# Single tiles behind each norm, another order of the last taps, a moved table load, and means subtracted on TensorE

**Profile.** The page is one execution under the profiler, slowest core; times in us unless marked ns, Lnnn a source line. Parts: engine busy times, 40 slices in busy tenths (PEclk is TensorE's granted clock), DMA queues, the critical chain, the costliest instruction groups (busy, mean ns, idle before and its releaser), DMA issues.

```text
span 1621.4 us, 30943 instructions
## 1 busy us (share of the span) xinstructions
PE 1568.0 (97%) x12430; PEld 1489.0 (92%) x12430; DVE 790.1 (49%) x1185; ACT 591.5 (36%) x872; POOL 249.6 (15%) x272
## 2 busy tenths in 40 slices
PE   6999999999999999999999999999999989999996
PEld 5999999988798999999888999999997789999996
DVE  3433335565487434344654434345557684444444
ACT  3433333342155333333343433333346444333332
POOL 1100002240334000012230000002252051000121
PEclk9999999999999999999999999999999999999998
DMA  9545456469972554556417555556556723333441
GB/s 367 179 158 191 171 205 240 154 227 280 293 299 87 189 178 170 191 195 226 156 53 248 184 190 172 180 196 245 191 206 239 270 92 129 122 126 120 139 143 39
DMA packets 86747, 301.65 MB, mean 186 GB/s; under 512 B 10784, under 2 KB 14160, under 8 KB 85328
## 3 DMA queue, kind: packets, MB, share of 16 engines
q1 hardware_dynamic: 83296, 294.09, 52.3%
q10 hardware_dynamic: 3360, 6.26, 1.4%
HBM read 283.31 MB, written 6.32 MB: 179 GB/s over the span
## 4 chain that ended last, share of the span: by engine, by line
PE 88%; DVE 5%; ACT 2%; issue 2%; DMA 2%; POOL 1%; SPq 1%; ACTq 0%; DVEq 0%; POOLq 0%
PE bank L1462 71%; PE bank L1470 6%; PE bank L1499 3%; PE bank L1690 2%; PE bank L1630 2%; DMA land<-ADA 1%; DVE z L1061 1%; DVE z L1054 1%; PE bank L1779 1%; DVE hL L1152 1%; DVE wL L1019 1%; PE bank L1748 1%; PE bank L1726 0%; DMA taps<-cw_d 0%; ACT wH L763 0%
## 5 line engine op out<-in xcount | busy, mean ns | idle before, releaser
L763 ACT ACTIVATE wH<-raw 128x1024 fp32r<-128x1024 f32 x328 | 346.0, 1058 | 506.3 <-PE bank L1462 466.5
L1462 PE MATMUL bank<-hH,wH 128*128 128x384 f32 x1496 | 504.6, 337 | 0.9 <-DVE wL L1019 0.9
L1462 PE MATMUL bank<-hH,wL 128*128 128x384 f32 x1496 | 500.3, 334 | 0.0
L1019 DVE TENSOR_TENSOR wL<-raw,wH 128x1024 fp32r<-128x1024 f32 x328 | 415.0, 1291 | 174.5 <-ACT wH L763 171.5
L1462 PE MATMUL bank<-hL,wH 128*128 128x384 f32 x1496 | 499.8, 334 | 0.0
L1462 PEld LDWEIGHTS bank<-hH,wH 128*128 128x128 f32 x1496 | 280.8, 188 | 8.1 <-issue 7.3
L1462 PEld LDWEIGHTS bank<-hL,wH 128*128 128x128 f32 x1496 | 280.9, 188 | 0.4
L1462 PEld LDWEIGHTS bank<-hH,wL 128*128 128x128 f32 x1496 | 280.8, 188 | 0.0
L1197 DVE TENSOR_TENSOR tmp<-sg,bank 128x384 f32<-128x384 f32 x88 | 48.8, 554 | 444.2 <-PE bank L1462 423.0
L1462 PE MATMUL bank<-hidH,wH 128*128 128x384 f32 x704 | 237.4, 337 | 0.0
L1462 PE MATMUL bank<-hidH,wL 128*128 128x384 f32 x704 | 235.3, 334 | 0.0
(11 more groups left out here) (209 smaller groups left out, 1517.2 us busy)
## 6 DMA issues: line engine op xcount, KB each, us to landing
raw<-W SPq DMA_DIRECT2D x328, 512.0 KB, 3.8
araw<-ADA SPq DMA_DIRECT2D x88, 512.0 KB, 6.2
land<-ADA SPq DMA_DIRECT2D x16, 512.0 KB, 15.2
gapE<-ADA SPq DMA_DIRECT2D x16, 512.0 KB, 4.1
KTb<-kt_d SPq DMA_DIRECT2D x8, 1024.0 KB, 7.2
Vb<-v_d SPq DMA_DIRECT2D x8, 1024.0 KB, 5.2
gapH<-ADA SPq DMA_DIRECT2D x12, 512.0 KB, 6.2
gapL<-ADA SPq DMA_DIRECT2D x12, 512.0 KB, 5.0
```

The lines of the kernel that those rows point to most:

```text
L763: a.activation(wH[:, slot, :], raw[:, slot, :], ACT.Copy).then_inc(w_hi, 1)
L1019: v.tensor_tensor(wL[:, slot, :], raw[:, slot, :], wH[:, slot, :].bitcast(F32), ALU.subtract)\
L1462: op = mm(out, tile_w(w, slot, k), m[:, k0 + k, :], start=start and k == 0 and q == 0, stop=stop and k == nk - 1 and q == 2)
```

**Timings so far.**

| What | Value |
|---|---|
| median time of three executions | 1627.47 us |
| the profiled execution's own time | 1623.21 us |
| its span in the trace | 1621.4 us |
| TensorE matmul busy | 1568.0 us, 97% |
| VectorE busy | 790.1 us, 49% |
| ScalarE busy | 591.5 us, 36% |
| GpSimd busy | 249.6 us, 15% |
| share of TensorE in the chain that ended last | 88% |
| granted TensorE clock, mean | 0.995 |

**Task.**

```python
def _layer_norm(x, g, b):
    mu = jnp.mean(x, axis=-1, keepdims=True)
    var = jnp.mean(jnp.square(x - mu), axis=-1, keepdims=True)
    return (x - mu) * lax.rsqrt(var + LN_EPS) * g + b

def _modulate(x, shift, scale):
    return x * (1 + scale[:, None, :]) + shift[:, None, :]

# per layer, c_act = silu(c); shift, scale, gate from c_act @ w_ada + b_ada
h  = _modulate(x, shift[0], scale[0])
x  = _layer_norm(ALPHA * x + 0.5 * gate[0] * ((silu(h @ w_gate) * (h @ w_up)) @ w_down), ...)
h  = _modulate(x, shift[1], scale[1])
mix = conv_module(h)        # layer 0: pw1, GLU, depthwise conv of 31 taps, layer norm, silu, pw2
mix = fox_attention(h)      # layer 1: q, shared k and v, forget bias, softmax, w_o
x  = _layer_norm(ALPHA * x + gate[1] * mix, ...)
h  = _modulate(x, shift[2], scale[2])
x  = _layer_norm(ALPHA * x + 0.5 * gate[2] * swiglu(h), ...)
```

**Change tried.** Behind the norms, all helpers that went by parts of 1, 1, 2, 2 and 2 tiles go by single tiles (the start of the program keeps its parts), and `lead` waits for each tile. The order on VectorE is mean, `rest` of two tiles before, scale. The last taps are loaded by SyncE, ahead of three modulation pieces, and no longer by ScalarE. The ScalarE table for the square root is loaded one refill earlier in the projections. In norm 2 the sums of tile 6 are formed on TensorE and not on GpSimd. In the last norm, TensorE puts each of the tiles 3 to 7 into a PSUM bank with an identity matmul and adds the negative mean with another, and VectorE only scales them; ScalarE's last step goes by single tiles.

```diff
-PARTS = ((0, 1), (1, 1), (2, 2), (4, 2), (6, 2))
+START_PARTS = ((0, 1), (1, 1), (2, 2), (4, 2), (6, 2))
+PARTS = tuple((k, 1) for k in range(D // P))
...
+        LAST_MEANS, LAST_BANKS = 3, (0, 1, 2, 3, 7)
+        SUMMED = [KT - 1 if n == 2 else KT for n in range(7)]
...
-            for s, kq in ((0, 2), (0, 3), (1, 0), (1, 1), (1, 2), (1, 3)):
+            for s, kq in ((0, 2), (0, 3), (1, 0)):
                 piece(B_CONV_GAP[s], kq)
+            sp.wait_ge(cv_mm, KT - 2)
+            load_taps(sp, KT - 1)
+            for kq in range(1, 4):
+                piece(B_CONV_GAP[1], kq)
             sp.wait_ge(cv_mm, KT - 1)
...
-                for k in range(1, KT - 1):
+                for k in range(1, SUMMED[n] - 1):
                     add_tile(n, k)
                     add_square(n, k)
...
-                for k0, nk in PARTS:
+                for k0, nk in PARTS if mi else START_PARTS:
...
                 a.activation(mS[:], MEAN[:, 0:T], ACT.Copy).then_inc(ms_done, 1)
+                if n == 6:
+                    a.activation(cS[:], MEAN[:, 0:T], ACT.Copy, scale=-1.0).then_inc(ms_done, 1)
...
             square(1, KT - 4)
-            act.wait_ge(cv_mm, KT - 2)
-            load_taps(act, KT - 1)
             square(1, KT - 3)
...
+                    if d == KT - 1:
+                        a.preload_act_table(ACT.Sqrt)
                     refill(u + RING + d, d % RING)
...
-                a.preload_act_table(ACT.Sqrt)
                 square(n_ln, KT - 1)
...
-                act.wait_ge(zn_done, KT * 6 + max(k + 1, 2 * (k // 2) + 2 if k > 1 else 0))
+                act.wait_ge(zn_done, KT * 6 + k + 1)
...
                     rest(*h, 0, 1)
-                mean_out(2, 2)
-                scaled(2, 2)
-                if h:
+                    mean_out(2, 1)
+                    scaled(2, 1)
+                    mean_out(3, 1)
                     rest(*h, 1, 1)
-                mean_out(4, 2)
-                scaled(4, 2)
-                if h:
-                    rest(*h, 2, 2)
-                mean_out(6, 2)
-                if h:
-                    rest(*h, 4, 2)
-                scaled(6, 2)
-                if h:
-                    rest(*h, 6, 2)
+                    scaled(3, 1)
+                    for k in range(4, KT):
+                        mean_out(k, 1)
+                        rest(*h, k - 2, 1)
+                        scaled(k, 1)
+                    rest(*h, KT - 2, 1)
+                    rest(*h, KT - 1, 1)
+                else:
+                    mean_out(2, 1)
+                    scaled(2, 1)
+                    for k in range(LAST_MEANS, KT):
+                        dve.wait_ge(c_mm, 7 + k - LAST_MEANS + 1)
+                        v.tensor_tensor(z[:, k, :], bank[LAST_BANKS[k - LAST_MEANS]][:, 0:T], rstd[:], ALU.mult)\
+                            .then_inc(zn_done, 1)
...
-                    if k < 2:
+                    if k < 2 or ready:
                         pe.wait_ge(hl_done, KT * ready + k + 1)
...
+                for k in range(SUMMED[n] - 1, KT - 1):
+                    pe.wait_ge(z_ready, 2 + KT * n + k + 1)
+                    mm(MEAN[:, 0:T], ones, z[:, k, :], start=False, stop=False)
+                    pe.wait_ge(sq_done, KT * n + k + 1)
+                    mm(VAR[:, 0:T], ones, sqb[:, k % 2], start=False, stop=False)
...
+            def last_tile(k):
+                mm(bank[LAST_BANKS[k - LAST_MEANS]][:, 0:T], ident, z[:, k, :], start=True, stop=False)
+
+            def last_mean(k):
+                mm(bank[LAST_BANKS[k - LAST_MEANS]][:, 0:T], ident, cS[:], start=False, stop=True).then_inc(c_mm, 1)
+
+            last_tile(LAST_MEANS)
+            last_tile(LAST_MEANS + 1)
+            pe.wait_ge(ms_done, 8)
+            last_mean(LAST_MEANS)
+            last_mean(LAST_MEANS + 1)
+            for k in range(LAST_MEANS + 2, KT):
+                last_tile(k)
+                last_mean(k)
```

**Outcome.** The kernel now needs 1.1% less time.

The kernel after takes 1608.1 us (median of four, 1607.79 to 1610.58) against 1625.51 us for the kernel before on the same chip: a ratio of 0.9894, 95% interval 0.9871 to 0.9917, 17.4 us.

What follows compares the result with a forecast made beforehand. TensorE, busy for 97% of the span, was taken to bound the kernel. Gains of 10 (low halves), 2 (taps), 2.2 (end), 0.5 (table load) and 0 (sums) make 14.7 us; forecast 1613 us, range 1608 to 1621.

Steps and rivals of the forecast that it cites:

- the stall of TensorE in the middle of the first units behind each norm: Waits for low halves behind the norms, 1.80 us while tiles 2 and 3 come as a pair: 10 of 12.6 us won.
- The slowest helper: Behind the norms: GpSimd, addition 1.00 us for one tile, with the product some 1.6 us a tile, under TensorE's 2.1.
- the way to a slower kernel: Fixed cost per tile above the k step: TensorE waits 0.7 us at six tiles behind six norms, about 1638 us; chance 0.04.
- The taps: TensorE's wait for the last taps: loading them ahead of three pieces wins 2 of 3.4 us.
- The end: Serial chain of VectorE and ScalarE: five subtractions leave VectorE, ScalarE's last step becomes one tile; 2.2 us won.
- The table load: ScalarE's load ahead of the last square, made earlier: may give 0.5 us.
- The sums of norm 2 on TensorE: At the second norm: trades a wait of 1.5 us for about as much work, 0 us won.

**Why the prediction was nearly right, and where it was wrong.**

The forecast was 1613 us, 14.5 below the 1627.47 of before, in a range of 1608 to 1621; measured were 1608.1, 17.4 below the 1625.51 of its series. The cause is the one forecast; the total was 3 us too small, one term came to nothing, and one helper was misjudged. Between the two traces the gain is 15.2 us, close to the forecast sum of 14.7, and that is in part luck: the units behind the norms gave 4 us more than forecast, and the stretch of the last taps lost 3 us where 2 were to be won.

- **Main cause: the stall of TensorE in the middle of the first units behind each norm.** With tiles 2 and 3 as a pair, TensorE stood 1.80 us behind norm 2 until both had gone through all helpers. With the single tiles alone the kernel before went from 1627.62 to 1612.93 us, 14.7 us; with all of the change but them it stayed at 1620.81. The full gain takes two things: with single tiles but TensorE waiting for pairs the time was 1615.29 us, 7.7 us above the kernel of the same series that also waits singly (the full change but for the load of the taps).
- **Its size was taken too small.** The prediction took 10 of the 12.6 us that TensorE's matmuls waited for the low halves, and on these rows 10.2 went (12.6 to 2.4). But the leads, the first units behind each norm, gained 14.0 us between the fixed points of the two traces (2.2, 1.9, 3.8, 2.4, 1.5, 2.2 behind norms 0 to 5; the 3.8 behind norm 2 and the 2.2 behind norm 5 are counted from the first low half). The matmul rows understate a wait, since a matmul is recorded with 0.334 us where the next starts 0.173 us later. On the weight loads the same waits were 14.7 + 2.7 = 17.4 us before and 4.8 + 0.2 = 5.0 us after, 12.4 us less. The other 1.6 us came from the clock, which no term had: behind its 1.80 us of idle time at norm 2 the kernel before had a granted clock of 0.74 from 505.4 to 512 us, and 72 matmuls took 14.33 us, against 12.77 at the same place in the run of the change without the single tiles; after the whole change it stayed at 1.00. That run without the single tiles in turn had such a fall, 1.6 us each, behind norms 3 and 5. So of the eight leads behind norms 2 to 5 in the two traced kernels with pairs, three ran on behind the stall at a lower clock, and none did in the four with single tiles.
- **The slowest helper was named wrongly.** The forecast made GpSimd the bottleneck with 1.6 us a tile, from an addition of 1.00 us. In the kernel after that addition takes 0.60 us and the product 0.66; VectorE, with the mean, the low half and the scale in one queue, sets 1.83 us a tile. What the sum needed, less than TensorE's 2.1 us, still held, and so the way to a slower kernel, a fixed cost per tile on GpSimd and in the semaphores above that step, did not open: none of the leads waits at every tile.
- **The taps: 2 us were forecast, nothing came.** The step that failed is that the new order puts the load ahead of three pieces that it had shared the engines with. In the kernel before, ScalarE issued it at 431.78 us, and SyncE sent these three from 432.22 us on: the load was ahead of them already. In the kernel after it is issued at 430.69 us, behind three other pieces that went out from 427.75 us, and lands 7.15 us later (7.79 before) while the DMA engines are full (share 1.00). TensorE waited 3.7 instead of 3.4 us. Then the 112 products of the last taps took 7.49 instead of 4.76 us, because the granted clock was 0.63 there and 1.00 in the trace of the kernel before; so this stretch lost some 3 us between the traces. With the load put back on ScalarE TensorE waited 4.0 us and the kernel took 1607.62 us, no other time. In the Trainium skill, the page "DMA: Bandwidth & Descriptors", section "Issuing engines are not separate DMA queues", says that transfers of all issuing engines run on the same 16 DMA engines and interleave. These two runs agree with it: 7.15 us to landing from one queue, 8.91 from the other, and TensorE held to within 0.3 us.
- **The end: 2.2 us forecast, 2.3 measured.** From the last sum on TensorE to the end of the span it is 14.95 us before (1606.45 to 1621.4) and 12.61 after (1593.59 to 1606.2). ScalarE now sets it.
- **The table load: 0.5 forecast, 0.9 measured** behind norm 5, where the load of 1.28 us had stood on the chain ahead of the last square. From the start of the 144 projection matmuls ahead of that norm to its first low half it is 33.2 us in the kernel before and with the single tiles alone, and 32.3 us in the four kernels that load the table earlier. **The sums of norm 2 on TensorE: 0 forecast, 0.5 measured** up to the first low half.
- **Open:** the change without the single tiles gained 6.8 us where the traces account for 3.7; a clock that falls more often in the kernel before (mean 0.990 to 0.993 in its executions of that series, 0.995 in its profiled one) would be one reason, and is not shown. And 0.6 us in the attention, which the change barely touches, was not followed up.

**What to carry to other kernels.**

Where a chain of helpers feeds TensorE in steps, set the rate of one tile through the slowest helper against the time that TensorE needs for one tile. Here the helper was faster (1.83 against 2.1 us), and single tiles took most of the stall away although they cost more instructions, but fully only where the consumer also waited for single tiles. Read such stalls on the weight loads and not only on the matmuls, and look at the granted clock behind them. A load that landed late while all DMA engines were full was not mended here by another queue; fewer bytes in flight or an earlier free slot would be the next things to try, and no run here shows them. Before counting on a new order of loads, look in the timeline at what each queue had issued by then.

**What the runs showed of the hardware.**

The clock behind the wait for the last taps was not the same from trace to trace. TensorE waited 3.4 us in the kernel before and went on at a granted clock of 1.00, 4.76 us for the 112 tap products. In the five other traces it waited 3.0, 3.5, 3.7, 4.0 and 4.1 us, and the mean granted clock over the products was 0.72, 0.63, 0.63, 0.78 and 0.74, with up to 7.49 us for them. In the Trainium skill, the page "TensorE: Matmul & The Clock Gate", section "What's actually happening", says that the clock falls to half, 1.2 GHz, when the engine has been idle. The five traces agree in kind, the kernel before is the exception; this one stretch moved the time by up to 2.7 us, more than most terms of the sum. Behind the norms, too, a wait of 1.8 us was followed by a granted clock of 0.74 in one place (norm 2 of the kernel before) and of 1.00 in others (its norms 3 and 5).

GpSimd's addition of one tile (128x128) took 1.00 us in the kernel before, while VectorE subtracted the mean of two tiles (1.16 us from 498.52 us on), and 0.60 us at the same place in the kernel after, beside VectorE's work on single tiles: a helper's time per tile in the old order is no bound for the new one. That VectorE's longer instruction caused it is not shown.
